# Gate vectors' column sums issued ahead of the scan values on TensorE

## The chip, the cores and the metric

The kernel runs on all 8 cores of one Trainium2 chip. The cores do not talk to each other: each computes 64 of the 512 latent tokens from its own copy of the inputs. The metric is the device time in microseconds of the slowest core.

## The reference, cut to what matters

One layer of a hybrid backbone: 512 latent tokens and 256 context tokens of width 1024. Every matrix below is a slice of the weights.

```python
shift, scale, gate = jnp.split((jax.nn.silu(c) @ w_mod + b_mod)[:, None, :], 3, axis=-1)
h  = _rms(x, norm_gain) * (1.0 + scale) + shift          # latent tokens
hc = _rms(ctx, norm_gain) * (1.0 + scale_c) + shift_c    # context tokens
o_a = (softmax(q1 k1^T) - lam * softmax(q2 k2^T)) @ v    # differential attention, 8 heads
o_h = forward scan + backward scan                        # gated linear recurrence, 8 heads; its values are h @ W_i
y = (sigmoid(h @ gA) * (ya @ w_ba) + sigmoid(h @ gH) * (yh @ w_bh)) @ w_o
x = x + gate * y
```

`gate`, the last third of the modulation vector, is the quantity that the change touches. It is 1024 numbers, and it is used only in the last line.

## The kernel before, in words

All work is written out by hand for five queues: TensorE (PE), ScalarE (ACT), VectorE (DVE), GpSimd (POOL) and SyncE (SP, which issues every DMA). Each executes its instructions in the order written and waits on semaphores.

The weights come as units of 1024 x 256 (1 MB). For most units ACT and DVE make an upper and a lower part, and PE multiplies three products (`mm3`, L453 to L456). Up to about 350 us the kernel builds the modulated tokens `hT`, the gates of the scan, the keys and the scan's scores. Then follow the stages around the change:

- The loop at L764 runs over d = 0 to 7. In each step PE computes one head's attention scores (`scores`, L746 and L747), one block of token sums for the scan (`token_sums`, L733: 18 matmuls of 512 columns), and the transposes of the head before (`weights_T`, L749, six transposes, L755). ACT copies each finished sum from PSUM into `sumH` (L1112) and increments `sum_copied`.
- Meanwhile DVE makes `gacc` (L1257 and L1258): the product of the gate's weights with `silu(c)`, summed over the 8 blocks of rows but not yet over the 128 partitions.
- Behind the loop PE waits for the copy of the last sum (`pe.wait_ge(sum_copied, KB)`, L814). It then computes `scan_values(0)`, a unit of weights by `sumH`, 32 records of matmuls of 64 columns at L535; then `weights_T(7)`, the last head's transposes; then `gate_values()` (L805), eight matmuls of one column with a matrix of ones, which end the sum of `gacc` over the partitions (16 records at L810, result in PSUM bank 2); then `scan_values(1)`.
- PE then waits for the last head's weights (`wTh_ready`, `wTl_ready`), and eight more token sums follow, for the attention (`mm3` again), with `scan_values(2)` behind the sum 1, `scan_values(3)` behind the sum 3 and the scan's norm behind the sum 4.
- The tail multiplies both branches with their output matrices and ends with `x + gate * y` (L1623), where DVE reads `gatev`, the copy of the gate (L1542).

`gate_values` itself waits for two things: that the exponentials of seven heads are done (bank 2 is then free) and that the four parts of `gacc` are there.

Of the kernel before, what the change touches and what calls it, by code (L numbers as in the profile page):

```python
# [172 lines left out]
def hybrid_layer(nc, a, out):  # L173
    with ExitStack() as ctx:
# [275 lines left out]
        def _(pe):  # L450
# [77 lines left out]
            def scan_values(u):  # L528

                n = index("i", u)  # L530
                raw_wait(pe, n)
                for cb in range(2):
                    o = slice((2 * u + cb) * TOK, (2 * u + cb + 1) * TOK)
                    for k in range(KB):
                        last = mm(ps[3][:, o], wraw[RAW[n]][:, k, cb * P:(cb + 1) * P], sumH[:, k, o],  # L535
                                  start=(k == 0), stop=(k == KB - 1))
                last.then_inc(plain_used, 1)
# [211 lines left out]
            def weights_T(h):  # L749

                pe.wait_ge(scaled_ready, h + 1)
                if h > 0:
                    pe.wait_ge(wsum_ready, h)
                for t in range(TILES):
                    last = nc.tensor.transpose(two(6)[:, t * P:(t + 1) * P], E_[:, h % 2, t * P:(t + 1) * P], ident)  # L755
                last.then_inc(wT_ready, 1)
# [48 lines left out]
            def gate_values():  # L805
                pe.wait_ge(exp_ready, HEADS - 1)
                pe.wait_ge(gacc_ready, 4)
                for u in range(4):
                    for cb in range(2):
                        last = mm(ps[2][:, 2 * u + cb:2 * u + cb + 1], gacc[:, u, cb * P:(cb + 1) * P],  # L810
                                  ones[:, 0:1], start=True, stop=True)
                last.then_inc(gv_ready, 1)

            pe.wait_ge(sum_copied, KB)  # L814
            scan_values(0)
            weights_T(HEADS - 1)
            gate_values()
            scan_values(1)
            pe.wait_ge(wTh_ready, HEADS)
            pe.wait_ge(wTl_ready, HEADS)  # L820
# [1005 lines left out]
```

## Time and profile before

| | us |
|---|---|
| median of 3 runs | 508.68 (508.58 to 509.44) |
| profiled execution, slowest core | 508.34 |
| its span in the profile (core 5) | 506.8 |
| spans of the eight cores | 500.8 to 506.8 |
| PE busy | 473.3, 93% of the span |
| DVE, ACT, POOL busy | 316.3, 237.4, 70.0 |

### The profile page before, as it was taken

The numbers are of one execution on the slowest core, as the hardware profiler recorded it, in microseconds if no ns is written. First come the engines' busy times: TensorE is split into PE (matmuls) and PEld (weight loads), VectorE is DVE, ScalarE is ACT, GpSimd is POOL, SyncE is SP. The second block draws the span as 40 slices with busy tenths as digits, with TensorE's granted clock in tenths as the row PEclk, the third lists the DMA queues.
The fourth block names the chain that finished last, engine by engine and source line by source line (L and its number), as shares of the span: only waits on it lengthen the run. The fifth ranks groups of instructions, "written<-read, shape, count | busy, mean of one in ns | idle before, by whom it ended". The sixth has DMA issues, their size and how long they took to land.

```text
span 506.8 us, 8825 instructions; the slowest of 8 cores (500.8 to 506.8 us)
## 1 busy us (share of the span) xinstructions
PE 473.3 (93%) x3218; PEld 424.7 (84%) x3218; DVE 316.3 (62%) x487; ACT 237.4 (47%) x342; POOL 70.0 (14%) x80
## 2 busy tenths in 40 slices
PE   0996789899999999999999999999999999999997
PEld 0973569788998988889999999998777898889997
DVE  1678796757776798867657575666758200257681
ACT  3687555833435463255154545237646500447350
POOL 0100020000000000000447873235000000000000
PEclk9998999889999999999999999999999959999999
DMA  7999357744434534345504050400041388267910
GB/s 233 330 319 241 125 176 238 211 125 131 160 124 134 201 125 161 132 166 182 219 18 167 0 167 2 167 1 2 0 167 32 134 233 304 101 214 239 298 46 22
DMA packets 12745, 76.60 MB, mean 151 GB/s; under 512 B 1376, under 2 KB 1952, under 8 KB 5024
## 3 DMA queue, kind: packets, MB, share of 16 engines
q1 hardware_dynamic: 12704, 76.05, 45.8%
q8 instruction: 26, 0.43, 0.3%
q14 instruction: 15, 0.12, 0.1%
HBM read 75.79 MB, written 0.26 MB: 150 GB/s over the span
## 4 chain that ended last, share of the span: by engine, by line
PE 86%; ACT 4%; DVE 4%; issue 3%; DMA 1%; POOL 1%; ACTq 0%; DVEq 0%; SPq 0%; POOLq 0%
PE PS L454 16%; PE PS L455 15%; PE PS L456 15%; PE PS L469 4%; PE PS L470 4%; PE PS L535 3%; PE PS L614 3%; PE PS L549 3%; PE PS L521 2%; DVE wsplit L1233 2%; PE PS L604 2%; PE PS L728 2%; PE PS L603 2%; ACT wsplit L897 2%; PE PS L800 2%
## 5 line engine op out<-in xcount | busy, mean ns | idle before, releaser
L1233 DVE TENSOR_TENSOR wsplit<-wraw,wsplit 128x2048 fp32r<-128x2048 f32 (+1 forms) x50 | 98.9, 1989 | 38.8 <-ACT wsplit L897 37.2
L897 ACT ACTIVATE wsplit<-wraw 128x2048 fp32r<-128x2048 f32 (+1 forms) x50 | 82.0, 1641 | 11.5 <-DMA wraw<-w_units 11.5
L454 PE MATMUL PS<-hT,wsplit 128*128 128x512 f32 (+1 forms) x192 | 70.9, 369 | 2.4 <-DVE hT L1276 2.1
L455 PE MATMUL PS<-hT,wsplit 128*128 128x512 f32 (+1 forms) x192 | 69.0, 359 | 0.0
L456 PE MATMUL PS<-hT,wsplit 128*128 128x512 f32 (+1 forms) x192 | 69.0, 359 | 0.0
L454 PE MATMUL PS<-wsplit,hT 128*128 128x256 f32 x192 | 55.3, 288 | 0.0
L456 PE MATMUL PS<-wsplit,hT 128*128 128x256 f32 x192 | 54.3, 283 | 0.0
L455 PE MATMUL PS<-wsplit,hT 128*128 128x256 f32 x192 | 54.3, 283 | 0.0
L469 PE MATMUL PS<-wsplit,hown 128*128 128x256 f32 x192 | 47.2, 285 | 1.6 <-POOL hown L1641 1.6
L470 PE MATMUL PS<-wsplit,hown 128*128 128x256 f32 x192 | 46.1, 280 | 0.0
L454 PEld LDWEIGHTS PS<-hT,wsplit 128*128 128x128 f32 x192 | 37.0, 193 | 8.7 <-issue 3.8
L455 PEld LDWEIGHTS PS<-hT,wsplit 128*128 128x128 f32 x192 | 37.0, 193 | 5.4 <-issue 0.5
L456 PEld LDWEIGHTS PS<-hT,wsplit 128*128 128x128 f32 x192 | 36.9, 192 | 5.4
L469 PEld LDWEIGHTS PS<-wsplit,hown 128*128 128x128 f32 x192 | 36.1, 188 | 2.5 <-issue 2.0
L454 PEld LDWEIGHTS PS<-wsplit,hT 128*128 128x128 f32 x192 | 36.8, 192 | 0.3
L455 PEld LDWEIGHTS PS<-wsplit,hT 128*128 128x128 f32 x192 | 36.8, 192 | 0.0
L456 PEld LDWEIGHTS PS<-wsplit,hT 128*128 128x128 f32 x192 | 36.8, 192 | 0.0
L470 PEld LDWEIGHTS PS<-wsplit,hown 128*128 128x128 f32 x192 | 36.1, 188 | 0.2
L1039 ACT ACTIVATE raw<-PS 128x512 f32<-128x512 f32 x12 | 7.2, 599 | 50.7 <-PE PS L456 37.2
L1410 DVE TENSOR_REDUCE ssn<-raw 128x8 f32<-128x512 f32 x12 | 8.2, 685 | 32.4 <-ACT raw L1040 32.4
L614 PE MATMUL PS<-rms_diag,xt 128*128 128x128 f32 x96 | 14.7, 319 | 13.2 <-DVE rms_diag L1283 12.9
L910 ACT ACTIVATE prod<-PS 128x256 f32<-128x256 f32 (+1 forms) x42 | 15.8, 378 | 22.6 <-PE PS L801 9.6
(255 smaller groups left out, 1020.6 us busy)
## 6 DMA issues: line engine op xcount, KB each, us to landing
wraw<-w_units SPq DMA_DIRECT2D x47, 1024.0 KB, 6.5
wraw<-w_f SPq DMA_DIRECT2D x8, 512.0 KB, 4.2
wraw<-w_b SPq DMA_DIRECT2D x8, 512.0 KB, 3.4
xt<-tokens SPq DMA_DIRECT2D x3, 1024.0 KB, 12.5
wraw_more<-w_units SPq DMA_DIRECT2D x3, 1024.0 KB, 10.4
wraw_scan<-w_units SPq DMA_DIRECT2D x3, 1024.0 KB, 10.0
wraw_exp<-w_units SPq DMA_DIRECT2D x3, 1024.0 KB, 9.1
wraw_key<-w_units SPq DMA_DIRECT2D x2, 1024.0 KB, 13.1
```

What stands on the lines that cost most here:

```text
L454: mm(dst, xh, yh, start=first, stop=False)
L455: mm(dst, xh, yl, start=False, stop=False)
L456: return mm(dst, xl, yh, start=False, stop=last)
L469: mm(dst, both(k), split_buffer(m)[:, 0, k, :], start=(k == 0), stop=False)
L470: last = mm(dst, both(k), split_buffer(m)[:, 1, k, :], start=False, stop=(k == KB - 1))
L521: last = mm(dst[:, j * TOK:(j + 1) * TOK], prod[:, o % 2, cb * P:(cb + 1) * P], c["sel"], start=True, stop=True)
L535: last = mm(ps[3][:, o], wraw[RAW[n]][:, k, cb * P:(cb + 1) * P], sumH[:, k, o], start=(k == 0), stop=(k == KB - 1))
L549: last = mm(ps[HALF_BANK[u // 2]][:, at], wraw[RAW[n]][:, k, cb * P:(cb + 1) * P], sumA[:, k, o], start=(k == 0), stop=(k == KB - 1))
L614: last = mm(two(b)[:, k * P:(k + 1) * P], xt[:, t, k * P:(k + 1) * P], rms_diag[:, t, :], start=True, stop=True)
L897: f(split_buffer(m)[:, 0, :, 0:w], raw_unit(n), ACT.Copy).then_inc(hi_ready, 1)
L910: f(prod[rows, o % 2, :], ps[3 + o % 2][rows, 0:UC], ACT.Copy).then_inc(prod_copied, 1)
L1233: v.tensor_tensor(s[:, 1, :, 0:w], raw_unit(n), s[:, 0, :, 0:w].bitcast(F32), ALU.subtract).then_inc(lo_ready, 1)
```

## The change

`gate_values()` moves from its place behind the last head's transposes to the place ahead of the wait for the last sum's copy. Nothing is added or removed.

```diff
+            gate_values()
             pe.wait_ge(sum_copied, KB)
             scan_values(0)
             weights_T(HEADS - 1)
-            gate_values()
             scan_values(1)
             pe.wait_ge(wTh_ready, HEADS)
             pe.wait_ge(wTl_ready, HEADS)
```

## Rows read from the trace of the kernel before

**Rows 1.** Spans and mean granted clock, by core.
```profile
core 2: 500.8 us, clock 0.986
core 5: 506.8 us, clock 0.976
core 7: 501.7 us, clock 0.980
```
**Rows 2.** Chain that ended last, core 5: start, length, engine, tile, line.
```profile
400.69 0.61 ACT sumH L1112
401.54 3.76 PE PS L535 x32
...
405.95 1.68 PE PS L810 x16
407.64 6.76 PE PS L535 x32
...
417.49 0.43 PE PS L455
...
418.44 0.23 PE PS L455
```
**Rows 3.** Timeline, core 5: start, length, engine, line, operation, [idle before].
```profile
400.43 0.82 PE L755 MATMUL PS<-small,E__116 128*128 128x128 f32 x6
...
401.54 3.76 PE L535 MATMUL PS<-sumH,wraw 128*128 128x64 f32 x32 [0.29 <-ACT sumH L1112]
...
405.13 0.82 PE L755 MATMUL PS<-small,E__116 128*128 128x128 f32 x6
...
405.79 1.84 PE L810 MATMUL PS<-ones,gacc 128*128 128x1 f32 x16
...
407.50 6.89 PE L535 MATMUL PS<-sumH,wraw 128*128 128x64 f32 x32
...
408.05 0.56 DVE L1509 TENSOR_TENSOR wTl<-wsum,wTh 128x384 fp32r<-128x384 f32 x1 [0.72 <-ACT wTh L1130]
...
414.15 0.77 PE L454 MATMUL PS<-wTh,hk 128*128 128x512 f32 x1
```
**Rows 4.** Stretches, core 5: length, each engine's busy time, PEclk, DMA share, GB/s.
```profile
400.43:407.70 7.27, 6.98 (x63) 6.77 (x62) 1.67 (x3) 2.38 (x5) 0.00 (x0) 1.00 0.00 0
407.70:417.94 10.24, 10.24 (x41) 9.47 (x41) 0.63 (x2) 0.24 (x1) 0.00 (x0) 0.50 1.01 285
417.94:424.36 6.42, 6.42 (x30) 5.30 (x30) 0.00 (x0) 0.60 (x1) 0.00 (x0) 1.00 1.00 320
```
**Rows 5.** The same stages on core 2, timeline and stretch.
```profile
400.43 3.76 PE L535 MATMUL PS<-sumH,wraw 128*128 128x64 f32 x32 [0.29 <-ACT sumH L1112]
...
406.39 3.76 PE L535 MATMUL PS<-sumH,wraw 128*128 128x64 f32 x32
400.43:430.00 29.57, 29.57 (x191) 26.71 (x192) 3.63 (x6) 5.50 (x8) 0.00 (x0) 1.00 0.82 257
```
**Rows 6.** The same on core 7, timeline and the stretch of the low clock.
```profile
398.03 3.76 PE L535 MATMUL PS<-sumH,wraw 128*128 128x64 f32 x32 [0.29 <-ACT sumH L1112]
...
402.29 1.84 PE L810 MATMUL PS<-ones,gacc 128*128 128x1 f32 x16
...
408.46 0.77 PE L454 MATMUL PS<-wTh,hk 128*128 128x512 f32 x1
406.58:413.42 6.84, 6.84 (x23) 5.78 (x23) 0.00 (x0) 0.00 (x0) 0.00 (x0) 0.50 1.01 359
```
**Rows 7.** The same on core 3.
```profile
404.80 1.84 PE L810 MATMUL PS<-ones,gacc 128*128 128x1 f32 x16
406.54:416.78 10.24, 10.24 (x41) 9.55 (x42) 0.64 (x2) 0.40 (x1) 0.00 (x0) 0.50 1.00 295
```
**Rows 8.** An earlier stretch on core 5.
```profile
97.08:103.90 6.82, 6.35 (x17) 5.22 (x18) 6.16 (x14) 3.23 (x4) 0.00 (x0) 0.50 0.32 129
```
**Rows 9.** `gacc` on core 5: durations in ns, first and last start.
```profile
L1258 DVE SCALAR_TENSOR_TENSOR gacc<-wraw,small,gacc x28: 475/479/486, 358.2 to 388.9; 128x256 f32<-128x256 f32 x28
```

## The prediction

> **What bounds the kernel now.** I read the list of cores first. The time is that of the slowest core, and the cores differ by 6.0 us though they run the same program: 506.8 us on core 5, 501.7 on core 7, 500.8 on core 2, the longest at the lowest mean clock [rows 1]. So part of the time is a matter of TensorE's clock, and that part has to be placed before anything else. The chain of waits shows the stages around the change on the slowest core: a copy of ACT, then PE alone, small products at L535, the gate's products at L810, small products again, and then the large sums [rows 2]. All of this is on the path. The one place in it where PE isn't working is the wait that the change fills.
>
> The timeline gives that place exactly [rows 3]. The transposes start at 400.43. As one group of six follows the next group after 0.66 us (405.13 to 405.79), they release PE at 401.09; the next product starts at 401.54 with 0.29 us of idle before it, ended by ACT's copy of `sumH` (400.69 to 401.30 in the chain [rows 2]). Starts are 3.59 us apart over the first block of 32 records, 0.66 over six transposes and 1.71 over the gate's 16 records. The second block of the same 32 records takes 6.65 us, from 407.50 to 414.15.
>
> The stretches say why: the granted clock is 1.00 until 407.70, 0.50 for 10.24 us and 1.00 again, and PE is busy through all of the low stretch [rows 4]. It falls when PE has done the transposes and the gate's one-column products, with PE busy for 6.98 of the 7.27 us before it. It comes back 3.79 us after the large sums have begun at 414.15. Core 7 shows the same: gate products from 402.29, fall at 406.58, sums from 408.46, back at 413.42 after 6.84 us [rows 6]. Core 3: gate products from 404.80, fall at 406.54, back after 10.24 us [rows 7]. Core 2 alone goes through the same instructions at 1.00 [rows 5].
>
> The price can be read from what is left of the span after the first product at L535: 105.3 us on core 5 (506.8 - 401.54) [rows 1, 3], 103.7 on core 7 (501.7 - 398.03) [rows 1, 6], 100.4 on core 2 (500.8 - 400.43) [rows 1, 5]. A low stretch of 10.24 us costs 4.9 us here and one of 6.84 us costs 3.3 us. So there is 0.3 us in the wait and 4.9 us in the clock, and the prediction is a question of what the new order does to the second.
>
> **The change part by part.** *The wait.* `gate_values` starts where the idle time is. The copy is complete at 401.30, 0.21 us after the transposes release PE, and the gate's products need 1.71 us. The wait is then fully covered: -0.29 us. Its cover is large, 1.4 us more than it needs.
>
> *The moved instructions* are as many as before: eight matmuls, 16 records, 1.71 us at the high clock [rows 3], on the path in either place, so 0. Their inputs are long there: the last product into `gacc` starts at 388.9 and takes 0.48 us [rows 9]; the seventh head's exponentials are due before its transposes, which precede. No wait is added. DVE reads the result in an unchanged place behind `wTl`, so it gains nothing.
>
> *What is moved back.* The first scan block and the last head's transposes come 1.71 - 0.29 = 1.42 us later. Behind the transposes stand ACT and DVE for that head's weights: `wTl` ends at 408.61 [rows 3], 2.66 us after the gate's products take over in the chain at 405.95 [rows 2]. In the new order the transposes at the high clock end at 407.06 and `wTl` at 409.7; the large sums would want it at 410.65 at the earliest. It fits with 0.9 us to spare, and by more if the clock is low. SP issues the loads behind the first scan block and behind the transposes later by the same 1.4 us; the first of them brings a unit that PE wants behind the fourth large sum. These too cost nothing, at most 0.3 us if the queue is tighter than I think.
>
> *The clock.* With the new order the one-column products come directly behind transposes again, but ahead of both scan blocks. The fall came 1.91 us after their start on core 5 [rows 3, 4], 1.74 on core 3 [rows 7] and 4.29 on core 7 [rows 6]. What precedes it is the same in all: PE busy with transposes and then columns of one, and a little of the scan. I take it that the fall follows these products, and moves with them. They now start at 401.09. The middle of the distances, 3.0 us, puts the fall at 404.1, the ends at 402.8 and 405.4. In the old order the fall meets the second block; in the new one it meets the first, and everything up to the large sums is still to come.
>
> The new course on core 5, step by step. Gate products 401.09 to 402.80. First block from 402.80: 1.3 us done at the high clock by 404.1, 2.29 us left. The slow rate is from the second block of before: 0.20 us of its 6.65 lay ahead of the fall, so 6.45 us at the low clock did what takes 3.39 at the high one, a factor of 1.90. The 2.29 us become 4.35, end 408.45 (2.06 us more). Transposes at the low clock are shown nowhere in these stages; they cost between 0.66 us (no effect) and 1.25 (the same factor of 1.90), and I take 1.25, as their records have the same 0.11 us pitch as the scan's: 0.59 more, end 409.7. The second block: 3.59 x 1.90 = 6.82 us against 6.65 before, 0.17 more, end 416.5. Then the large sums, which take 0.43 us each at the low clock against 0.23 at the high one [rows 2], until the clock returns. On core 5 that was 3.79 us after their start [rows 3, 4], on core 7 4.96 [rows 6]; no core recovered while the scan's small products ran. Between the two I take 4.4, the middle, and 0.6 us more at the low clock costs 0.6 x (1 - 0.23/0.43) = 0.3 us.
>
> Sum: -0.29 (wait) + 2.06 (rest of the first block) + 0.59 (transposes) + 0.17 (second block) + 0.3 (first large sums) = +2.8 us. The profiled execution took 508.34, and 508.34 + 2.8 = 511.1; the median of the runs shown is 0.34 above the profiled one, so I predict 511.5. The low stretch would be some 17 us long (404.1 to 420.9) where it was 10.24.
>
> The bounds of the unknowns: a fall at 402.8 or 405.4 moves the second term by 1.3 x 0.90 = 1.2 us either way; the transposes take off up to 0.6; the return of the clock moves the last term by 0.3 either way, or, if it comes back early in the sums, by 1.8 us less (all 3.79 us of before at 1 - 0.23/0.43). They will not all fall to one side; the forecast's own range is 509.7 to 513.0.
>
> A rule to weigh: PE is busy for all but 0.29 us of the 7.27 us ahead of the fall, and the clock falls all the same [rows 4]. The Trainium skill, "TensorE: Matmul & The Clock Gate", section "Why this matters for your kernels", says that idle gaps of PE between bursts of matmuls cost the clock. By that rule the change, which takes away the only gap, could only help, and the time would be that of the first rival or less. The trace disagrees with idle time as the cause: what precedes each fall is thin work.
>
> **The rivals.** *Only the wait goes.* If the clock falls at the same cost as before, the wait's 0.29 us are all: 508.4, no measurable change. For it: the low stretch came in two fixed lengths, 6.84 and 10.24 us. Against it: work that costs 1.9 times as much at the low clock now stands behind the fall and not ahead of it.
>
> *The clock doesn't fall on the slow cores.* The one-column products now follow soon after the dense sums, with 0.66 us of transposes between, where before they followed 3.59 us of half-filled products and 0.66 of transposes. If what stands before counts, all cores could go the way of core 2: 4.9 + 0.3 us less, 503.5. It decides from the point at which no slow core sees the fall, as the slowest sets the time. For it: 64-column products alone ran at 1.00 for 3.59 us on every core shown, and one core in eight is spared already. Against it: on cores 5 and 3 the clock fell within 1.9 us of the first one-column product [rows 3, 4, 7], and transposes stand directly ahead of these products in both orders. And the slowest core has had its clock low once before, at 97.08 [rows 8], so it starts this stage late whatever happens here.
>
> *It falls late or for a shorter time*, in the second block as on core 7: 1.6 us less than before (105.3 against 103.7) and the wait: 506.8. Against it: the products that precede the fall come 4.7 us earlier.
>
> **How the numbers follow.** Forecast 0.74, of which 0.02 lies above 513.0 and 0.03 below 509.7; only the wait 0.08; no fall on the slow cores 0.13; a late or short fall 0.05. A measurement of this kernel tells some 0.2% from no change, 1.0 us: faster is below 507.7, 0.13 + 0.05 = 0.18; same is up to 509.7, 0.08 + 0.03 = 0.11; slower 0.71. The range that leaves out no more than 2 in 10 is 508.0 to 513.0: the forecast's own with the case that only the wait goes.
>
> **What would show it.** Right: in the timeline of the slowest core, L810 directly behind the transposes with no idle time ahead of L535; the granted clock falling during the first block of L535, 2 to 4 us after L810 begins; the last head's transposes spread to about 1.2 us; the second block at 6.8 us on all slow cores; the clock back 4 to 5 us into the large sums; a remainder after the start of L810 some 2.8 us longer than the old order's. Wrong: a second block of 3.59 us on the slowest core, or a low stretch of at most 10.24 us; and a shifted start of the whole stage (before L810 nothing is changed) would mean that my comparison is off for a reason that isn't in the change.

## The result and the profile after

The changed kernel takes 511.79 us (median of 5 runs, 510.74 to 512.09) against 509.29 for the kernel before (5 runs, 508.58 to 509.61). The ratio is 1.0054 with a 95% interval of 1.0040 to 1.0068: 2.5 us slower, at least 2.0 by the interval. The forecast was 511.5, slower. In some executions of any of these kernels one die shows a lower clock and the time is as a rule some per cent longer; such runs are left out of every ratio and of the medians of the experiments.

The list of cores of the kernel after, against [rows 1]:

```profile
core 0: 498.8 us, clock 0.986
...
core 2: 498.2 us, clock 0.986
...
core 4: 498.6 us, clock 0.986
...
core 7: 510.3 us, clock 0.970
```

The cores now stand further apart: 12 us where it was 6. Cores 0, 2 and 4 are faster than any core was, and the slowest is 3.5 us slower than the slowest was. The time goes by the slowest.

The chain of waits of the slowest core, core 7, answers to [rows 2] (start, length, engine, tile, line):

```profile
401.32 0.66 PE PS L755 x6
401.97 1.68 PE PS L810 x16
403.65 5.50 PE PS L535 x32
409.15 1.28 PE PS L755 x6
410.43 6.72 PE PS L535 x32
```

ACT's copy is gone from the chain: PE follows PE all the way. But the first block of small products takes 5.50 us and the last head's transposes 1.28. The timeline of the same core, against [rows 3]:

```profile
401.16 0.82 PE L755 MATMUL PS<-small,E__116 128*128 128x128 f32 x6
...
401.81 1.84 PE L810 MATMUL PS<-ones,gacc 128*128 128x1 f32 x16
...
403.52 5.63 PE L535 MATMUL PS<-sumH,wraw 128*128 128x64 f32 x32
...
408.94 1.49 PE L755 MATMUL PS<-small,E__116 128*128 128x128 f32 x6
```

No idle time stands ahead of L535 any more. The stretches of core 7, against [rows 4] (length, the busy times of PE, PEld, DVE, ACT and POOL, PEclk, DMA share, GB/s), give the reason for the lengths:

```profile
401.16:405.10 3.94, 3.94 (x37) 3.94 (x36) 1.11 (x2) 1.61 (x3) 0.00 (x0) 1.00 0.00 0
405.10:422.18 17.08, 17.08 (x71) 15.92 (x71) 1.19 (x3) 1.01 (x2) 0.00 (x0) 0.50 0.64 186
422.18:426.00 3.82, 3.82 (x18) 3.15 (x17) 0.00 (x0) 0.60 (x1) 0.00 (x0) 1.00 0.94 309
```

The clock falls to 1.2 GHz 3.29 us after the first one-column product, in the first block, and stays low for 17.08 us where it was 10.24. PE is busy without any gap from the transposes on. Core 0 goes through the same instructions at 2.4 GHz:

```profile
397.81:430.00 32.19, 32.19 (x216) 29.31 (x215) 4.60 (x6) 6.82 (x10) 0.00 (x0) 1.00 0.69 237
```

From the start of the transposes ahead of the stage to the end of the span there are 109.1 us on core 7 after (510.3 - 401.16) and 106.4 on core 5 before (506.8 - 400.43): 2.8 us more. The spans of these two cores differ by 3.5 us; the other 0.7 us lies ahead of the stage, where nothing was changed (401.16 against 400.43), and the medians, 2.5 us apart, don't show it. Core 0 after has 101.0 (498.8 - 397.81).

### The profile page after: what moved, and what is told of

It reads as the page before. It is cut to its first block, busy times and chain, and to the rows that moved or that the text cites. A ratio compares the mean times of both kernels' runs of the same rounds, so it can differ in the third digit from the quotient of the medians.

```text
span 510.3 us, 8825 instructions; the slowest of 8 cores (498.2 to 510.3 us)
## 1 busy us (share of the span) xinstructions
PE 476.8 (93%) x3218; PEld 427.8 (84%) x3218; DVE 316.7 (62%) x487; ACT 237.7 (47%) x342; POOL 70.0 (14%) x80
## 4 chain that ended last, share of the span: by engine, by line
PE 86%; DVE 4%; ACT 4%; issue 3%; DMA 1%; POOL 1%; ACTq 0%; DVEq 0%; SPq 0%; POOLq 0%
PE PS L454 16%; PE PS L455 15%; PE PS L456 15%; PE PS L469 4%; PE PS L470 4%; PE PS L535 4%; PE PS L614 3%; PE PS L549 3%; PE PS L521 2%; DVE wsplit L1233 2%; PE PS L604 2%; PE PS L728 2%; PE PS L603 2%; ACT wsplit L897 2%; PE PS L800 2%
```

## The experiments

**Theory**: one-column products (the thin ones) among transposes and 64-column products lower TensorE's clock; what stands behind the fall pays for it, until the sums with their products of 512 columns (the dense ones) bring it back, so moving them ahead of the scan blocks costs more than the wait brings. **Rivals**: the place or order itself lowers the clock, or the dependences of the gate's products do; or only idle time counts. Where the kernel before is named, it is the one of the same session.

### The gate's products between dense sums

```diff
-            gate_values()
             pe.wait_ge(sum_copied, KB)
...
                 token_sums(d, KB + d, wTh, wTl)
+                if d == 2:
+                    gate_values()
```

> The gate's eight one-column products stand behind the attention sum 2, between dense sums of 512 columns. Theory (the clock falls because of the one-column products among small products, and the price is the work behind the fall at 1.2 GHz): the granted clock stays at 1.00 from 400 us to the end of the tail on all cores, the wait of 0.29 us for the last sum's copy is back, the first and second scan blocks take 3.6 us each; time 4.9 us below the old order, 504.1. Rival (idle time or the stage as a whole lowers the clock): the fall stays, 508.7 or 0.3 more.

Measured: 504.57 us (504.00 to 505.06) against 508.98, ratio 0.9914 (0.9893 to 0.9934). On the slowest core, core 6, the timeline shows the wait back and both blocks short, and the clock at 1.00 for 100 us:

```profile
401.31 0.82 PE L755 MATMUL PS<-small,E__116 128*128 128x128 f32 x6
402.42 3.76 PE L535 MATMUL PS<-sumH,wraw 128*128 128x64 f32 x32 [0.29 <-ACT sumH L1113]
406.01 0.82 PE L755 MATMUL PS<-small,E__116 128*128 128x128 f32 x6
406.68 3.68 PE L535 MATMUL PS<-sumH,wraw 128*128 128x64 f32 x32
...
400.00:500.00 100.00, 98.78 (x705) 91.47 (x703) 41.32 (x46) 36.72 (x48) 0.00 (x0) 1.00 0.53 183
```

So the small products of the scan and the wait don't lower the clock by themselves, and the eight one-column products, which run here from 426.13 us on, don't either when dense sums stand around them.

### Between the last scores and the last scan sum

```diff
                     scores(d)
+                if d == KB - 1:
+                    gate_values()
                 token_sums(d, d, ATh, ATl)
```

(with the call of the changed kernel taken out)

> The gate's products stand inside the loop, between the last scores and the last scan sum, so ahead of everything small and with dense sums on both sides. Theory: no fall, 504.1, the same as with the products between the attention sums. Rival (any place ahead of the scan blocks lowers the clock for them, as the changed kernel does): a fall behind it and 511 to 512.

Measured: 504.03 us (503.09 to 504.94), ratio 0.9902 (0.9882 to 0.9923), and 1.00 through the stage on every core. The slowest, core 1, where the products start at 396.82 us:

```profile
390.00:495.00 105.00, 104.22 (x715) 95.04 (x714) 45.41 (x53) 41.12 (x56) 0.00 (x0) 1.00 0.57 193
```

Being earlier than the scan blocks does no harm; what stands around the products decides.

### The same place and count, but 64 columns wide

```diff
-                        last = mm(ps[2][:, 2 * u + cb:2 * u + cb + 1], gacc[:, u, cb * P:(cb + 1) * P],
-                                  ones[:, 0:1], start=True, stop=True)
+                        j = 2 * u + cb
+                        last = mm(ps[2][:, j * TOK:(j + 1) * TOK], gacc[:, u, cb * P:(cb + 1) * P],
+                                  ones[:, 0:TOK], start=True, stop=True)
...
-            v.tensor_tensor(gatev[:], ps[2][:, 0:KB], c["bm"][:, 2 * KB:3 * KB], ALU.add).then_inc(own_free, 1)
+            v.tensor_tensor(gatev[:], ps[2].rearrange("p (j t) -> p j t", t=TOK)[:, :, 0], c["bm"][:, 2 * KB:3 * KB], ALU.add).then_inc(own_free, 1)
```

(`TOK` is 64; the second part lets DVE read the result from every 64th column, which takes 0.16 us as before)

> The changed kernel with each of the gate's eight products made 64 columns wide instead of one (the same stationary operands, 16 records at the pitch of the scan's products, the result read from every 64th column). Theory (thin products): no fall at all though place and number of instructions are those of the changed kernel; first block 3.6 us, time 503.9. Rival (the place, the order or the wait does it): the clock falls as in the changed kernel, 511.8.

Measured: 503.55 us (502.70 to 503.95), ratio 0.9891 (0.9873 to 0.9909). The timeline and a stretch of the slowest core, core 4:

```profile
400.81 0.82 PE L755 MATMUL PS<-small,E__116 128*128 128x128 f32 x6
...
401.47 1.90 PE L811 MATMUL PS<-ones,gacc 128*128 128x64 f32 x16
403.20 3.74 PE L535 MATMUL PS<-sumH,wraw 128*128 128x64 f32 x32
406.77 0.82 PE L755 MATMUL PS<-small,E__116 128*128 128x128 f32 x6
407.44 3.68 PE L535 MATMUL PS<-sumH,wraw 128*128 128x64 f32 x32
...
400.00:500.00 100.00, 97.94 (x703) 90.98 (x701) 41.91 (x48) 36.28 (x48) 0.00 (x0) 1.00 0.53 183
```

This is the experiment that decides: order, place, dependences and number of instructions are those of the changed kernel, the products take 1.73 us from start to start instead of 1.71, and the time is about 8 us lower (511.79 and 503.55, from two sessions whose kernels before differ by 0.3). On TensorE only how many columns stream through the array is different. This version also has the lowest median of all.

### The wide products in the old order

The same edit on the kernel before.

> The old order with each of the gate's eight products 64 columns wide. Theory: thin products lower the clock in either place, so there is no fall here either; the only difference to the wide products in the new place is the uncovered wait of 0.29 us before the first scan block: 503.8 to 504.5. Rival (the old order has another cause for its low clock, such as the long run of small products): the low stretch from the end of the gate's products stays and the time is 508.7.

Measured: 504.43 us (504.03 to 504.90) against 509.31, ratio 0.9912 (0.9888 to 0.9936); the clock stays at 1.00 in the stage on every core. The slowest, core 0:

```profile
401.16 0.82 PE L755 MATMUL PS<-small,E__116 128*128 128x128 f32 x6
...
402.26 3.76 PE L535 MATMUL PS<-sumH,wraw 128*128 128x64 f32 x32 [0.29 <-ACT sumH L1113]
...
400.00:500.00 100.00, 98.56 (x704) 91.38 (x702) 41.39 (x46) 36.60 (x48) 0.00 (x0) 1.00 0.55 183
```

The old order had no other reason for its low clock. It also shows what the change would bring if nothing were thin. From the start of the transposes to the end of the span there are 101.0 us with the wide products in the new place (501.8 - 400.81), and with the wait 101.5 here (502.7 - 401.16) and 101.6 on core 6 of the first experiment (502.9 - 401.31). The medians of the two wide versions, 503.55 and 504.43, come from different sessions, and the intervals of their ratios overlap.

### Behind the second scan block

```diff
             scan_values(1)
+            gate_values()
             pe.wait_ge(wTh_ready, HEADS)
```

> The gate's products stand behind the second scan block, directly ahead of the dense attention sums. Theory (a fall behind them meets only what stands after): the two scan blocks run at 3.6 us, the clock falls on most cores during the first attention sums and those take 0.43 us per product for a while; price 1.5 to 3.5 us instead of 4.9, time 505.5 to 507.5. Rival (the order doesn't set the price): 508.5 to 509.

Measured: 504.50 us (503.00 to 505.98), ratio 0.9912 (0.9883 to 0.9940). The direction was as expected, the size wasn't: I had put the price at 1.5 to 3.5 us and the time at 505.5 to 507.5. Two stretches of the slowest core, core 3, where the gate's products start at 409.39 and the dense sums at 411.19:

```profile
400.51:411.12 10.61, 10.32 (x93) 10.11 (x91) 2.23 (x4) 2.63 (x5) 0.00 (x0) 1.00 0.42 120
411.12:414.54 3.42, 3.42 (x10) 2.74 (x10) 0.17 (x1) 0.00 (x0) 0.00 (x0) 0.50 0.97 249
```

The clock falls here too, on five of eight cores, but comes back after 3.42 us, in which PE has almost only dense sums. The price in this execution is 1.5 us (503.6 - 400.51 = 103.1, against 101.6). The medians don't show it: 504.50 here and 504.57 for the first experiment, in the same session. So with the same products the low stretch of the slowest core is 17.1, 10.2 and 3.4 us long as 7.8, 3.6 and 0 us of small work stand behind them (at the high clock: two blocks and the transposes, one block, none).

### Thin surplus products in the old place

The first experiment, with the eight one-column products once more, as surplus work whose result isn't used, behind the last head's transposes.

```diff
             weights_T(HEADS - 1)
+            pe.wait_ge(exp_ready, HEADS - 1)
+            pe.wait_ge(gacc_ready, 4)
+            for u in range(4):
+                for cb in range(2):
+                    mm(ps[2][:, 2 * u + cb:2 * u + cb + 1], gacc[:, u, cb * P:(cb + 1) * P],
+                       ones[:, 0:1], start=True, stop=True)
             scan_values(1)
```

> The gate's products between the attention sums, and the same eight one-column products once more, as surplus work into the same columns of the bank, behind the last head's transposes, where the old order has them. Theory: the fall is back on nearly all cores, at the old price: 504.5 + 1.7 for the surplus products + 4.9 for the clock = 511.1. Rival (the dependence of the gate's products, on their inputs or bank, is what matters and not their thinness): 506.2.

Measured: 511.43 us (510.99 to 511.89), ratio 1.0048 (1.0030 to 1.0065). The clock falls on seven of eight cores. On core 5, the slowest, the low stretch is back with its old length:

```profile
401.18 0.82 PE L755 MATMUL PS<-small,E__116 128*128 128x128 f32 x6
...
408.25 6.98 PE L535 MATMUL PS<-sumH,wraw 128*128 128x64 f32 x32
...
408.36:418.60 10.24, 10.24 (x42) 9.47 (x42) 0.56 (x1) 0.33 (x1) 0.00 (x0) 0.50 0.99 304
```

From the start of the transposes to the end there are 108.2 us (509.4 - 401.18) against 101.6 in the first experiment: 6.6 us more, 1.7 for the surplus products and 4.9 for the clock, the price that was expected. Products nobody waits for cost nearly three times their own length in what they do to the clock.

### Idle instead of thin

```diff
             weights_T(HEADS - 1)
-            scan_values(1)
             pe.wait_ge(wTh_ready, HEADS)
             pe.wait_ge(wTl_ready, HEADS)
+            scan_values(1)
```

(the gate's products between the attention sums)

> The gate's products between the attention sums, and PE's wait for the last head's weights ahead of the second scan block and not behind it: PE is idle for about 2.7 us between the last transposes and the second block. Theory (what matters is how little the array has to do, idle or thin): the clock falls on most cores for the second block and the first attention sums, 504.5 + 2.7 + 3.3 to 4.9 = 510.5 to 512. Rival (idle time does nothing, only one-column products): 507.2.

Measured: 511.90 us (511.72 to 512.61), ratio 1.0064 (1.0046 to 1.0082), within the expected 510.5 to 512. Core 4, the slowest:

```profile
410.26 7.06 PE L535 MATMUL PS<-sumH,wraw 128*128 128x64 f32 x32 [2.90 <-DVE wTl L1510]
...
409.12:419.36 10.24, 9.10 (x37) 8.65 (x38) 0.56 (x1) 0.23 (x1) 0.00 (x0) 0.50 0.99 303
```

2.90 us of idle PE lower the clock as 1.7 us of one-column products do, on all eight cores; on core 4 it is low from 409.12 on, before the second block begins. The rival that idle time does nothing falls. The one that only idle time counts falls with the changed kernel, whose clock fell without a gap. The Trainium skill, "TensorE: Matmul & The Clock Gate", section "Why this matters for your kernels", warns against idle gaps of TensorE between bursts of matmuls. This run agrees, for a gap of 2.90 us. The gap of 0.29 us, the one that the change takes away, did nothing by itself: it is there in the first experiment, at 1.00.

### Half of the products in the new place

```diff
+            gate_values((0, 1))
             pe.wait_ge(sum_copied, KB)
...
                 token_sums(d, KB + d, wTh, wTl)
+                if d == 2:
+                    gate_values((2, 3))
```

> Half of the gate's one-column products (0.85 us) ahead of the wait for the last sum's copy, as in the changed kernel, half behind the attention sum 2. Theory: half of the thin stretch among transposes and small products is too little to lower the clock; the wait is covered at no cost and the time is 504.2, 0.3 below all products between the sums. Rival (any one-column product in this place lowers it): 510 to 511.5.

Measured: 504.83 us (503.10 to 504.89), ratio 0.9903 (0.9869 to 0.9937). Four thin products cover the wait and the clock stays, in this stage on every core. Core 3, with core 5 the slowest:

```profile
402.25 0.82 PE L755 MATMUL PS<-small,E__116 128*128 128x128 f32 x6
...
402.90 0.95 PE L810 MATMUL PS<-ones,gacc 128*128 128x1 f32 x8
403.71 3.76 PE L535 MATMUL PS<-sumH,wraw 128*128 128x64 f32 x32
...
392.00:496.00 104.00, 103.51 (x714) 94.78 (x713) 45.28 (x54) 40.91 (x55) 0.00 (x0) 1.00 0.58 195
```

From the transposes' start to the end 101.05 us remain (503.3 - 402.25), as with the wide products. The gain from covering the wait, half a microsecond, is there in the profile and too small for the medians: 504.83 and 504.57 stand the other way round and the ratios, 0.9903 and 0.9914, this way, with overlapping intervals.

## Why the prediction was right, step by step

The mechanism was the one forecast and the sum nearly so: +2.8 us forecast, +2.8 in the profiles and +2.5 in the medians. Not every term had its size: the wait and the two blocks came out 0.5 us below the forecast together and the first large sums 0.4 above it, and that the sum was met so closely is luck. So it is with the 511.5 itself: it stood on a median of 508.68 that was 509.29 with two more runs, and it added 2.8 us where the medians show 2.5. Core 7 after against core 5 before, starts from the timelines, the fall and the return from the stretches:

| step | forecast | measured |
|---|---|---|
| the wait | -0.29 | -0.46 (transposes to next product 1.11 to 0.65) |
| fall after the first one-column product | 3.0 (1.7 to 4.3) | 3.29 (3.04 to 3.33 on the other four that fell) |
| rest of the first block | +2.06 | +1.83 (5.42 against 3.59) |
| last head's transposes | +0.59 | +0.62 (1.28 against 0.66) |
| second block | +0.17 | +0.04 (6.69 against 6.65) |
| first large sums | +0.3 (4.4 us low) | +0.7 (5.27 us low against 3.79) |
| sum | +2.8 | +2.7 |

- **The wait was mis-sized.** The timeline's idle time of 0.29 us isn't what it cost: start to start the transposes took 1.11 us with the wait and 0.65 without. Core 0 after, without a fall, has 101.0 us left where core 2 before had 101.5 (500.8 - 399.32, its transposes 1.11 us ahead of the product at 400.43 [rows 5]): half a microsecond in both ways of reading. The timeline counts idle time from the end of the transposes (400.43 + 0.82 = 401.25), and without a wait the next product starts 0.17 us ahead of that end, as the records overlap. The prediction had this in its own numbers, 401.54 - 401.09 = 0.45, and put the smaller figure into its sum.
- **The return of the clock was mis-sized.** I took 4.4 us of large sums at the low clock from two cores of before; it was 5.27 here and 4.8 to 5.3 on the others.
- **The place of the fall** held, and the factor of 1.90 for 64-column products nearly did (6.69 us for the second block, 1.86 times 3.59); that transposes pay about the same factor, for which no row stood, held too (1.28 against 0.66).
- **What was hidden stayed hidden.** In the changed kernel's timeline `wTl` of the last head is done at 413.08, ahead of the large sums at 416.91, PE has no wait in the stage, and the transfers that SP issues behind the first block came 3.1 us later than on core 5 before, counted from the transposes' start (409.23 - 401.16 against 405.37 - 400.43), without PE ever waiting for one.
- **The case of no fall came, on the wrong cores.** Three of eight cores were spared in the profiled execution, one of eight before, and at 498.2 to 498.8 us they are at least 2.0 below the fastest core of before. They are not the slow ones: the five that fell all had a low stretch near 96 to 104 us as well, as core 5 before [rows 8], and the three that were spared had none. A like association was in the trace of before, and the prediction has it only as an aside: the four cores with such an early stretch (3 to 6) were low for 10.24 us in this stage, the other four for 6.84 us or not at all. It is an observation: no run here separates its cause, and why some cores are spared stays open.
- **"Idle time isn't the cause"** was right for this kernel and would have been wrong as a rule, as the idle experiment shows.

## What to carry to other kernels

Filling a short wait of TensorE with one-column products can cost several times the wait (here 3.2 us of clock, beyond what the old order paid already, for 0.46): read the granted clock around the place first, and ask how much work stands behind the filler until dense products begin. Put thin products between dense ones, or make them wider where the array has room: eight products of 64 columns took 0.02 us more than eight of one and the kernel became 1.1% faster than before. Fewer of them can do as well: four instead of eight covered the wait at 1.00. On a kernel of several cores look at all of them, as the same program ran this stage at 1.00 on some and at 0.50 on others, and the slowest sets the time.

## What the runs showed of the hardware that I had not expected

- A low stretch of this stage ended only when dense sums had run for some microseconds (5.27 on core 7 after): 64-column products and transposes, which kept the clock at 2.4 GHz on core 0 after, didn't bring it back from 1.2 GHz in 11.8 us on core 7 (405.10 to 416.91).
- The low stretches of this stage had four lengths in all kernels: 3.42, 6.84, 10.24 and 17.08 us. The prices came in steps with them: 1.5 us for 3.42, 3.3 for 6.84, 4.9 for 10.24 and 8.1 for 17.08 (109.1 on core 7 after against 101.0 with the wide products).
- TensorE's wait for the last sum cost more than its idle time: 0.46 us from start to start where the timeline shows 0.29.
